# Who issues the first loads of the dense stage, and when its gathers may begin

## The diff under test

The three loads of `h` are issued by ScalarE's queue instead of SyncE's, ahead of ScalarE's first `sem_inc(g_used, ...)`. GpSimd waits for `hT`, the first `u_tile` and the first `v_tile` before its first gather. TensorE turns the first tile before it waits for `hT`.

```diff
         @block.sync
         def _(sp):
             for d in range(NDENSE):
                 sp.dma_start(hT[:, :, d * P:(d + 1) * P],
                              hT_dram[NB - NDENSE + d].rearrange("p (t n) -> p t n", n=P)).then_inc(hT_loaded, 16)
-            for i in range(NGATHER):
-                sp.dma_start(h[:, i, :], h_dram[2 + i]).then_inc(h_loaded, 16)
             with sp.Fori(0, HEADS) as o:
...
         @block.gpsimd
         def _(pool):
+            pool.wait_ge(hT_loaded, NDENSE * 16)
+            pool.wait_ge(u_landed[0], 16)
+            pool.wait_ge(v_landed[0], 16)
             with pool.Fori(0, HEADS) as o:
...
         @block.scalar
...
+            for i in range(NGATHER):
+                act.dma_start(h[:, i, :], h_dram[2 + i]).then_inc(h_loaded, 16)
             act.sem_inc(g_used, RING)
             take_half(0, 0, 0)
...
         @block.tensor
...
             pe.sem_inc(v_used, RING)
-            pe.wait_ge(hT_loaded, NDENSE * 16)
             turn_half(0, 0, 0)
             turn_half(0, 0, 1)
+            pe.wait_ge(hT_loaded, NDENSE * 16)
             unit(0, first=True)
```

## What the kernel has to compute

```python
u = expert_u[eb]                                                  # (tokens, heads, 16, 1024)
act = jax.nn.gelu(jnp.einsum('thkd,td->thk', u, hb)) * gb
return jnp.einsum('thk,thkd->td', act, expert_v[eb])
```

## Where the time went without the edit

| what | value |
|---|---|
| time, median of 3 runs (lowest to highest) | 3269.84 us (3267.84 to 3270.15) |
| time of the profiled execution | 3268.27 us |
| its span | 3266.6 us |
| mean granted TensorE clock | 0.888 |
| TensorE matmul busy, VectorE busy, GpSimd busy | 78%, 70%, 57% of the span |
| DMA rate from 1850 to 1900 us, and from 1900 to 2000 us | 405 and 379 GB/s |
| loads in the dense stage, median from issue to landing: `hT` (3 of 512 KB), `h` (3 of 512 KB), `u_tile` (512 KB each) | 7.3, 15.3 and 9.9 us |
| the same for a gather of `expert_u` rows | 11.2 us |

### One profiled run, no edit

How to read it: one execution, slowest core, us unless ns; L and a number is a source line. 1 busy time by engine, 2 the same in 40 slices (tenths; PEclk the granted TensorE clock), 3 DMA queues, 4 the chain that set the end, 5 groups by cost and what they waited for, 6 DMA issues and landing times. The chain is left out here.

```text
span 3266.6 us, 37520 instructions
## 1 busy us (share of the span) xinstructions
PE 2555.7 (78%) x10823; PEld 1493.7 (46%) x10823; DVE 2298.7 (70%) x5574; ACT 617.0 (19%) x1136; POOL 1846.2 (57%) x1833
## 2 busy tenths in 40 slices
PE   7779987575566633554463999999999999999994
PEld 1355654374455421322231555555555555555552
DVE  0189898359999994865772767676776777676776
ACT  1022212121222211222221111111111111111113
POOL 0077868006555454665663756676665666566661
PEclk9889998797888866776776999999999999999997
DMA  9500003127777678888989999999999999999994
GB/s 342 225 1 0 0 0 141 58 74 294 287 254 288 248 249 299 329 329 331 349 316 356 401 373 404 388 395 405 376 405 381 406 376 405 378 405 380 402 404 167
DMA packets 291086, 949.22 MB, mean 291 GB/s; under 512 B 29773, under 2 KB 67201, under 8 KB 288440
## 3 DMA queue, kind: packets, MB, share of 16 engines
q0 software_dynamic: 185376, 675.36, 54.3%
q1 hardware_dynamic: 105624, 272.80, 22.0%
HBM read 904.77 MB, written 43.28 MB: 290 GB/s over the span
## 5 line engine op out<-in xcount | busy, mean ns | idle before, releaser
L1769 PE MATMUL s_dense_ps<-hT_d,uT 128*128 128x384 f32 x2048 | 683.3, 487 | 0.0
L1778 PE MATMUL y_dense_ps<-v_tile,coef_dense 128*128 128x512 f32 x1536 | 680.5, 592 | 1.5 <-DVE coef_dense L1834 1.5
L858 POOL DMA_INDIRECT slots_d<-in_expert_v,wanted_d x384 | 483.6, 1259 | 221.5 <-DVE dots_d L866 122.9
L858 POOL DMA_INDIRECT slots_d<-in_expert_u,wanted_d x384 | 435.2, 1133 | 280.1 <-DVE y_all L886 169.7
L886 DVE SCALAR_TENSOR_TENSOR y_all<-slots_d,coef_d,y_all 128x1024 f32<-128x1024 f32 x384 | 497.4, 1295 | 29.6 <-DVE coef_dense L1834 13.4
L1769 PEld LDWEIGHTS s_dense_ps<-hT_d,uT 128*128 128x128 f32 x2048 | 380.1, 191 | 238.7 <-issue 2.0
L866 DVE CUSTOM_DVE_ANT_0 slots_d<-slots_d,h_d 128x1024 f32<-128x1024 f32 x384 | 447.2, 1223 | 35.9 <-DMA h_d<-h_scratch 20.5
L1778 PEld LDWEIGHTS y_dense_ps<-v_tile,coef_dense 128*128 128x128 f32 x1536 | 281.9, 190 | 308.7 <-issue 306.1
L963 POOL DMA_INDIRECT slots_r<-in_expert_u,wanted_r x128 | 175.5, 1371 | 182.6 <-PE y_ps L1027 148.4
L1727 ACT COPY uT<-uT_ps 128x512 f32<-128x512 f32 x256 | 149.4, 583 | 673.3 <-PE uT_ps L1761 673.3
L1834 DVE TENSOR_TENSOR coef_dense<-act_sb,g_tile 128x384 f32<-128x384 f32 x128 | 71.6, 560 | 261.1 <-ACT act_sb L1737 261.1
(11 more groups left out here) (216 smaller groups left out, 3079.0 us busy)
## 6 DMA issues: line engine op xcount, KB each, us to landing
u_tile<-in_expert_u SPq DMA_DIRECT2D x128, 512.0 KB, 9.9
v_tile<-in_expert_v SPq DMA_DIRECT2D x128, 512.0 KB, 7.8
table_scratch<-part SPq DMA_DIRECT2D x4, 6144.0 KB, 19.6
g_tile<-table_scratch SPq DMA_DIRECT2D x64, 384.0 KB, 10.2
w_ada_sb<-in_w_ada SPq DMA_DIRECT2D x8, 2048.0 KB, 13.2
w_out_sb<-in_w_ada SPq DMA_DIRECT2D x4, 2048.0 KB
w_proj<-in_w_in SPq DMA_DIRECT2D x4, 2048.0 KB, 11.2
w_proj<-in_w_query SPq DMA_DIRECT2D x4, 2048.0 KB, 15.2
```

Source lines behind the costliest of these rows:

```text
L858: pool.indirect_dma_start(self.slots[:, j, :], None, table, bass.IndirectOffsetOnAxis(ap=self.wanted[:, p, j:j + 1], axis=0)).then_inc(sel ...
L1769: ins = pe.matmul(s_ps[:, :], uT[:, s % 2, t, :], hT[:, t, :], start=(t == 0), stop=(t == DT - 1))
L1778: ins = pe.matmul(y_ps[d][i][:, :], coef[:, s % 2, d * P:(d + 1) * P], v_tile[:, s % RING, i * BANK:(i + 1) * BANK], start=first, stop=last)
```

## Expected

The prediction took TensorE to bound the dense stage from its second tile on; 19 us from an earlier first score, less 3 us waiting for coefficients and 2 us of low clock, made 14 us faster: 3256 us, range 3249 to 3265.

## On the chip

Run time stayed within half a per cent, down by 0.49%.

The changed kernel takes 3253.24 us (median of 5 runs, 3249.78 to 3256.55), the kernel before in the same comparison 3269.70 us (5 runs, 3267.84 to 3270.15): a ratio of 0.9951, 95% interval 0.9936 to 0.9965, so a little under 0.5% faster. The profiled execution took 3249.78 us; its span is 3248.0 us at a mean granted clock of 0.892.

What follows compares the result with a forecast made beforehand.

Steps and rivals of the forecast that it cites:

- TensorE bounds the stage from its second tile on: Dense stage: TensorE busy 400.00 of 400.00 us at full clock, 35.8 steps of 11.2 us, no idle time later.
- The first two tiles: Start of the dense stage: first tile estimated at 1766 and second at 1770, instead of landing at 1778.8 and 1789.6.
- the first score 19 us sooner: Start of the dense stage: score(0) starts some 19 us earlier, the gain in the sum.
- The working behind the first of these: First tile's landing: 5 MB of hT, h, first tile, table, v_tile and second tile at 394 GB/s are 13 us.
- The step that failed: First u_tile's issue: with h on another queue it is issued at about 1755 instead of 1759.6.
- What is given back: Start of the dense stage: gathers start at about 1767 instead of 1753.8, costing some 3 us and about 2 us.
- waiting for the first coefficients: Before the first coefficients: six dots need six gathers, coefficients come at about 1788, TensorE waits some 3 us.
- low clock: Start of the dense stage: about 2 us more go to TensorE's clock that is still low.
- The sum: Whole change: 19 - 3 - 2 = 14 us faster.
- The way to the other side: Steady stage: 5 MB of moved gathers come late, coefficients hold TensorE, 3278 us; chance of slower by over 0.2% 0.06.

## Review

### Why the prediction was right, and where it was not

The main cause of the outcome: the gathers no longer run while the first tiles of the dense half are being loaded. In the kernel before they moved 5.43 MB in the 26.3 us up to TensorE's first transpose. With GpSimd's wait as the only change, the kernel took 0.9954 of the time of before (0.9939 to 0.9968), and the whole change 0.9951 (0.9936 to 0.9965).

- That TensorE bounds the stage from its second tile on, so that a start that is earlier by so much ends the kernel earlier by as much, held. In both kernels TensorE is busy for 400.00 of 400.00 us between 1900 and 2300 us, and the changed one had the same lead behind its last product with `v_tile` as behind its first, 14.1 us counted from the stage's first load.
- The first two tiles were forecast 13.5 and 17.5 us after the stage's first load and the first score 19 us sooner. Measured: 12.9, 16.7 and 20.4 us. The working behind the first of these was right in part by luck. It took 5 MB, with the second tile in them, at the steady stage's 394 GB/s; up to the first tile's transposes the engines moved 4.0 MB at 312 GB/s, and the two errors cancel. The second tile, which the 5 MB already held, was put 4 us behind the first without a count.
- The step that failed is the credit given to the move of the loads of h to ScalarE's queue: the prediction had the first tile issued 4.6 us sooner because h was on another queue, and took that for a part of the gain. SyncE did begin to issue it 3.6 us after the stage's first load instead of 7.1, but needed 4.34 us for it instead of 0.34 and was done after 7.9 us instead of 7.4. With h left in SyncE's queue and GpSimd's wait added, the first two tiles came after 13.0 and 16.7 us all the same. With h moved and no wait in GpSimd, they came after 35.5 and 44.7 us, and the kernel was slower, 1.0039 of before (1.0025 to 1.0052). So a part that was counted as a help cost 8.3 us of the stage alone, and together with the new order of TensorE it left 1.3 us beside the wait, which one profile each can't tell from nothing. The total came out because the wait alone brings nearly all of it.
- What is given back was forecast as 3 us of waiting for the first coefficients and 2 us of low clock. Measured: 3.4 us, and 1.0 + 1.8 us for the first score and the first product, together 6.3 instead of 5 us. The second part of the low clock is not one that was left over from the start: the second score ran at the full rate, 5.33 us, and the product behind the wait took 7.11 instead of 5.32 us. In all four kernels in which the first product waited for coefficients it took 6.9 to 8.1 us; in the three in which it did not wait it took 5.32 us.
- The sum was 14 us for the stage, measured 14.1. It is that close because 1.4 us more were won than forecast and 1.3 us more given back. The median fell by 16.5 us; the rest lies ahead of the stage or in the scatter of the runs (3249.8 to 3256.6 us), and no experiment looked for it.
- The way to the other side was a debt of the DMA engines: gathers moved later and never made good. The debt is real, but the stage can pay it: 401 instead of 392 GB/s between 1900 and 2300 us. With the gathers held back for another 9.1 us the engines moved 404 to 405 GB/s up to 2300 us and VectorE waited 50 times for rows, 1.3 us at most; TensorE lost 3.9 us in the start and 0.4 us in all of the rest. VectorE, busy for 71% of the steady stretch, had the room for that.

### What to carry to other kernels

When a stage opens with several streams of loads, ask which of them the bounding engine needs first, and hold the others until that has landed: here it was worth 13 us of 1473, and what was held back was paid for later at a DMA rate 2% higher. Moving a load to another queue need not bring forward what stood behind it: it also adds a competitor, and with the gathers not held back it made the first tile 7 to 9 us later here. Look at packets and not at bytes alone: in this kernel a load in 500-byte packets beside gathers in 3,600-byte packets got a seventh of their bytes.

### What the runs showed of the hardware that was not expected

- How long SyncE needs to issue a load depends on what it issued before: the first tile, 512 KB, took it 0.34 us behind `hT` and h in its own queue, with gathers running or not; 4.05 to 4.34 us right behind `hT`, with h on ScalarE's queue and no gathers; and 12.55 to 13.49 us right behind `hT` with gathers running.
- The gathers' queue and SyncE's, both with work, sent packet for packet, whatever a packet held: 1031 against 1030 packets over 11 us, 3.76 against 0.52 MB.
- The highest DMA rate held over 50 us or more in this stage was 405 to 406 GB/s, in the kernel before as in the changed one.
- A wait of 3.26 us of TensorE ahead of a product went with a product of 7.11 us at a mean granted clock of 0.76, where it takes 5.32 us at the full one. The length of the wait did not set the cost: behind waits of 4.20, 4.40 and 9.04 us the product took 8.11, 7.78 and 6.91 us.
- Behind its first product with `v_tile` the stage took 1415.8 us in six of the seven kernels, to within 0.02 us, and 1416.2 us in the one whose gathers were held longest.
